# Attention's grouped-query blocks: the row of negative maxima multiplied for two key tiles at once, in four 32-row strips

**Profiler page.** One profiled execution on the slowest core, in us unless ns is written; L12 is line 12 of the kernel. 1 busy time (PEld: TensorE's weight loads), 2 busy tenths in 40 slices (PEclk: granted clock), 3 DMA queues, 4 the chain that ended last, 5 costly groups with the idle time before them and its releaser, 6 DMA issues. The chain is left out here.

```text
span 3049.8 us, 43153 instructions
## 1 busy us (share of the span) xinstructions
PE 2931.3 (96%) x15760; PEld 2202.7 (72%) x15760; DVE 2275.5 (75%) x3170; ACT 1330.0 (44%) x1911; POOL 1382.1 (45%) x833
## 2 busy tenths in 40 slices
PE   5999978999999999999999979999999999999997
PEld 3889865566666566666658858887888888887886
DVE  4445456788888888788778887776777768887788
ACT  3222233444444444444443455555555544433452
POOL 1233324677867767686732243333333144313520
PEclk7999989999999999999999989999999999999999
DMA  6232379524354332434147875447444587887883
GB/s 262 60 88 78 102 235 328 119 70 86 93 119 95 81 80 61 90 75 85 36 138 263 291 291 191 153 153 304 152 152 152 187 314 295 300 308 282 302 304 131
DMA packets 252013, 526.65 MB, mean 173 GB/s; under 512 B 35568, under 2 KB 110832, under 8 KB 240624
## 3 DMA queue, kind: packets, MB, share of 16 engines
q1 hardware_dynamic: 244080, 497.74, 50.6%
q10 hardware_dynamic: 7744, 26.41, 2.2%
HBM read 363.19 MB, written 160.76 MB: 172 GB/s over the span
## 5 line engine op out<-in xcount | busy, mean ns | idle before, releaser
L1368 DVE TENSOR_REDUCE h_mpart<-a_mx 128x1 f32<-128x512 f32 x920 | 537.4, 631 | 154.2 <-PE a_mx L1473 141.0
L1297 POOL TENSOR_TENSOR a_acc_p<-a_acc_p,a_pf 128x1024 f32<-128x1024 f32 x237 | 573.0, 2418 | 152.1 <-ACT a_pf L1348 121.6
L1348 ACT ACTIVATE a_pf<-o_y 128x1024 f32<-128x1024 f32 x432 | 442.1, 1027 | 381.6 <-PE o_y L1520 374.9
L2575 PE MATMUL f_bank<-slots,f_wx 128*128 128x512 f32 x2304 | 534.5, 392 | 14.2 <-DMA slots<-s_uc 8.7
L2583 PE MATMUL f_bank<-slots 128*128 128x512 f32 x2352 | 538.6, 390 | 3.2 <-DVE slots L2342 3.1
L2575 PEld LDWEIGHTS f_bank<-slots,f_wx 128*128 128x128 f32 x2304 | 436.4, 190 | 107.3 <-DMA slots<-s_uc 10.3
L2583 PEld LDWEIGHTS f_bank<-slots 128*128 128x128 f32 x2352 | 442.3, 188 | 96.3 <-DVE slots L2342 4.4
L2521 POOL TENSOR_TENSOR f_work<-raw_rows 128x512 f32<-128x512 f32 x160 | 220.5, 1380 | 381.4 <-DVE f_wx L2335 369.5
L2530 POOL TENSOR_TENSOR f_y<-f_y,raw_rows 128x1024 f32<-128x1024 f32 x72 | 197.2, 2739 | 342.3 <-DMA raw_rows<-in_w 342.3
L2356 DVE TENSOR_TENSOR f_work<-f_work,f_bank 128x512 f32<-128x512 f32 x256 | 174.2, 680 | 135.3 <-ACT f_work L2220 124.5
L573 PE MATMUL p_main<-win_hi,u_hi 128*128 128x512 f32 (+2 forms) x528 | 196.8, 373 | 15.2 <-PEq L75 14.4
(11 more groups left out here) (290 smaller groups left out, 5081.6 us busy)
## 6 DMA issues: line engine op xcount, KB each, us to landing
raw_rows<-s_hx SPq DMA_DIRECT2D x112, 512.0 KB, 4.2
f_y<-in_w SPq DMA_DIRECT2D x104, 512.0 KB, 5.4
raw_rows<-in_w SPq DMA_DIRECT2D x72, 512.0 KB, 6.1
raw_rows<-in_w SPq DMA_DIRECT2D x32, 1024.0 KB, 4.9
s_hx<-stream SPq DMA_DIRECT2D x128, 256.0 KB, 2.7
s_hx<-f_work SPq DMA_DIRECT2D x96, 256.0 KB, 2.0
raw_rows<-in_w_ada SPq DMA_DIRECT2D x8, 2048.0 KB, 9.0
low<-s_mix SPq DMA_DIRECT2D x32, 512.0 KB, 5.6
```

Source lines behind the costliest of these rows:

```text
L1297: nc.gpsimd.tensor_tensor(acc[:, :], left[:, :], pf[(b * KT + kt) % NPF][:, :], ALU.add).then_inc(added_p, 1)
L1348: nc.scalar.activation(pf[n % NPF][:, :], sc[n % 2][:, :], ACT.Exp, scale=SCALES[0 if is_mla(b) else 1]).then_inc(exped, 1)
L1368: nc.vector.reduce_max(mpart[b % 2][:, s + 4 * half, k:k + 1], bank(("pair", c), half)[:, 0:CHUNKS[k][1]], AX.X).then_inc(mx_read, 1)
L2575: mm = nc.tensor.matmul(by_pair(bank[:, m % 8, :]), w[:, k], x[s][:, :, k * P:(k + 1) * P], start=(k == 0 and j == 0), stop=(k == 3 and j ...
```

**Timings so far.**

- median of 3 runs: 3053.77 us
- the profiled execution: its time, its span: 3051.65 us, 3049.8 us
- granted TensorE clock, mean: 0.979
- PE busy over the span: 2931.3 us (96%)
- ACT busy over the span: 1330.0 us (44%)
- exponentials of 128x1024, L1348: x432, 1027 ns each
- ScalarE idle ahead of them until scores come: 374.9 us
- matmuls of the maxima row in GQA blocks, L1520: x432 in all, median 388 ns each
- eight copies of the row, L1160, at 1069.51 us: 5.86 us in SyncE's queue
- PE busy in 1046 to 1090 us (a GQA block): 44.00 of 44.00 us

**Reference program.**

```python
def block_attention(q, k, v, n_kv):
    ...
    def one_block(qblk):
        s = jnp.einsum('bqkgd,blkd->bkgql', qblk, k).astype(jnp.float32) * scale
        p = jax.nn.softmax(s, axis=-1).astype(v.dtype)
        return jnp.einsum('bkgql,blkd->bqkgd', p, v)
...
    mo = block_attention(mq, kv[0], kv[1], MLA_HEADS)
    go = block_attention(gq, kv[2], kv[3], GQA_KV_HEADS)
```

**Modification.** In GQA blocks (not in MLA blocks) the product with the row of maxima leaves the list of each tile. For an even tile kt it is made for kt and kt+1 together: four matmuls of 32 rows, which close the banks of kt and open those of kt+1. Before them TensorE waits until the exponentials of the tile before are done. The odd tile then adds its three products to banks already begun. The row of maxima therefore stands twice in each 64-row half, so SyncE makes 16 copies for a GQA block in place of 8, and the first row is laid by 16 small matmuls in place of 8.

```diff
+        LINES = 2
+        lines_of = lambda b: 1 if is_mla(b) else LINES
+        rows_set = lambda b: 16 * QT * sum(lines_of(i) for i in range(1, b + 1))
...
+                for n in range(lines_of(b)):
+                    for half, strip in enumerate(STRIPS):
+                        at = strip.start + (ROPE if is_mla(b) else 32 * n)
...
+                            sp.dma_start(raw(to[:, t * P:(t + 1) * P]), raw(turned[r:r + 1, :])).then_inc(row_set, 16)
...
-                    ops = ((gk_hh, q[:, 0]), (gk_hh, q[:, 1]), (gk_ll, q[:, 0]), (g.ones, max_row[b % NBLK]))
+                    ops = ((gk_hh, q[:, 0]), (gk_hh, q[:, 1]), (gk_ll, q[:, 0]))
+                begun = not is_mla(b) and kt % 2 == 1
+                ends = is_mla(b) or kt % 2 == 1
...
+                        mm = nc.tensor.matmul(sc[n % 2][:, half * QB:(half + 1) * QB], x[strip, k], y[strip, :],
+                                              start=(m == 0 and not begun), stop=(ends and m == len(ops) - 1), skip_group_check=True)
+                    if ends and m == len(ops) - 1:
                         mm.then_inc(scored, 1)
                     for at, c in spots:
                         if at == m + 1:
                             pair(c)
+                if not ends:
+                    maxima_of_two(b, kt)
+                for at, c in spots:
+                    if at > len(ops):
+                        pair(c)
+
+            def maxima_of_two(b, kt):
+
+                n = b * KT + kt
+                need(pe, exped, n)
+                if kt == 0:
+                    if b:
+                        pe.wait_ge(row_set, rows_set(b))
+                    else:
+                        pe.wait_ge(row_copied, 1)
+                for t in range(2):
+                    for half, strip in enumerate(STRIPS):
+                        rows = slice(strip.start + 32 * t, strip.start + 32 * (t + 1))
+                        mm = nc.tensor.matmul(sc[(n + t) % 2][:, half * QB:(half + 1) * QB], g.ones[rows, :].bitcast(F32R), max_row[b % NBLK][rows, :],
+                                              start=(t == 1), stop=(t == 0), skip_group_check=True)
+                    if t == 0:
+                        mm.then_inc(scored, 1)
```

More of the change, by code:

```diff
@@ L1053, in stage_attend @@
         ROW_AT = lambda b: 2 * BATCH - 1 if b >= NBLK else ADA_TURN - 1
-        rows_set = lambda b: 16 * QT * b
+        LINES = 2
+        lines_of = lambda b: 1 if is_mla(b) else LINES
+        rows_set = lambda b: 16 * QT * sum(lines_of(i) for i in range(1, b + 1))
         in_g_of = lambda h: 16 * (1 + LOADS_G * h)
@@ L1154, in move_row @@
                     sp.wait_ge(scored, KT * (b - 1))
[L1155 to L1160, removed]
+                for n in range(lines_of(b)):
+                    for half, strip in enumerate(STRIPS):
+                        at = strip.start + (ROPE if is_mla(b) else 32 * n)
+                        to = mq[b % NBLK][at:at + 1, R_HM, :] if is_mla(b) else max_row[b % NBLK][at:at + 1, :]
+                        for t in range(QT // 2):
+                            r = half * (QT // 2) + t
+                            sp.dma_start(raw(to[:, t * P:(t + 1) * P]), raw(turned[r:r + 1, :])).then_inc(row_set, 16)
             load_values(sp, g, 0, in_g)
@@ L1481, in lay_first_row @@
                 for r in range(2):
[L1482 to L1485, removed]
+                    for n in range(LINES):
+                        for s in range(4):
+                            col = 32 + (4 * r + s) * P - DH * r - 32 * n
+                            mm = nc.tensor.matmul(at[:, s * P:(s + 1) * P], mcol[:, col:col + P], g.minus_ident_r[:, :],
+                                                  start=(r == 0 and n == 0 and s == 0), stop=(r == 1 and n == LINES - 1 and s == 3), skip_group_check=True)
                 mm.then_inc(row_done, 1)
@@ L1508, in scores @@
                     q = gq[:, b % NBLK]
-                    ops = ((gk_hh, q[:, 0]), (gk_hh, q[:, 1]), (gk_ll, q[:, 0]), (g.ones, max_row[b % NBLK]))
+                    ops = ((gk_hh, q[:, 0]), (gk_hh, q[:, 1]), (gk_ll, q[:, 0]))
+                begun = not is_mla(b) and kt % 2 == 1
+                ends = is_mla(b) or kt % 2 == 1
                 for m, (x, y) in enumerate(ops):
[L1511 to L1517, removed]
+                    if kt == 0 and is_mla(b) and m == len(ops) - 1:
+                        pe.wait_ge(row_set, rows_set(b))
+                        pe.wait_ge(padded, PADS)
                     for half, strip in enumerate(STRIPS):
-                        w = x[strip, :].bitcast(F32R) if x is g.ones else x[strip, k]
-                        mm = nc.tensor.matmul(sc[n % 2][:, half * QB:(half + 1) * QB], w, y[strip, :], start=(m == 0), stop=(m == len(ops) - 1))
-                    if m == len(ops) - 1:
+                        mm = nc.tensor.matmul(sc[n % 2][:, half * QB:(half + 1) * QB], x[strip, k], y[strip, :],
+                                              start=(m == 0 and not begun), stop=(ends and m == len(ops) - 1), skip_group_check=True)
+                    if ends and m == len(ops) - 1:
                         mm.then_inc(scored, 1)
```

**Outcome.** The edit cost 1.3% of the run time.

The changed kernel takes 3095.67 us (median of 4 runs, 3090.65 to 3100.53) against 3054.55 us for the kernel before (4 runs beside it). The ratio is 1.0134, with a 95% interval of 1.0117 to 1.0151: 41 us slower. The profiled execution spans 3096.5 us; TensorE's mean granted clock is 0.980, before 0.979, so the clock has no part in it.

What follows compares the result with a forecast made beforehand. The prediction took TensorE to bound the kernel where the change acts. It summed -25 for saved slots, +33 for shape passages, +3 for the wait and +2 for row copies to 13 us slower, predicting 3066 us, range 3036 to 3082.

Steps and rivals of the forecast that it cites:

- TensorE bounds the kernel where the change acts: In a GQA block: TensorE is busy without a gap while ScalarE waits for scores.
- The new wait adds little more: Before the maxima's product in GQA blocks: 3 us, put on batches with only grouped-query pairs, where TensorE already waits at times.
- Four strips side by side save one slot of 0.23 us for each pair of tiles: Maxima's product in GQA blocks: one 0.23 us slot saved per two key tiles, 108 times, 25 us at most.
- The passages from 64 to 32 rows and back cost 0.3 to 0.4 us: Around the maxima's product: two shape changes per pair of tiles, 0.15 to 0.2 us each, 32 to 43 us in all.
- Row copies, 2 us in block 1: SyncE's queue: doubled row copies, 5.86 us more there, have time except in block 1, put at 2 us.

**Why the prediction was wrong.**

The prediction had the direction and missed the size: 12 us slower were forecast, 41 came, and 3095.67 us lies outside the range of 3036 to 3082. Five of its steps are judged here. Where a sum over eleven blocks is given, it is that of the grouped-query (GQA) blocks after the first one, from one trace of each kernel; the changed kernel took 38.9 us more in them.

- **"TensorE bounds the kernel where the change acts."** Right, but incomplete. TensorE's matmuls cover a GQA block without a gap. Yet with two pairs of score banks TensorE and ScalarE run in a ring: last product of a tile, 0.44 us, exponential 1.03, 0.05 back, then the products of the tile that uses the same banks. In the kernel before, four products and a half-width pair then took 0.92 us, so two tiles lay 2.44 us apart (1043.03 to 1045.47). ("Pairs" are the rough score products from which the maxima of later blocks are found.) TensorE already waited for exponentials there, so little slack was left for a new wait.

- **"The new wait adds little more", 3 us. This is the step that failed.** The wait for the exponentials of the tile before, put alone into the kernel before, made it 3081.4 us against 3052.9, a ratio of 1.0087 (1.0053 to 1.0121): 28 us by the medians, with an interval of 16 to 37, and 20.5 us in the eleven blocks. The prediction compared the average of two tiles, 2.6 us through ScalarE, with the 2.8 us that two tiles take where latent-attention (MLA) pairs fill in, and so put nothing there. What decides is the way from the odd tile's last product to the even tile's: 0.44 + 1.03 + 0.05, 1.52 us. With MLA pairs these products had stood 1.39 us apart, and the second GQA blocks, which hold such pairs, rose from 43.37 to 45.3 us with the wait alone. In the first batch of a block with GQA pairs two tiles took 2.79 us: 1.27 of TensorE's own work from the even tile's product to the odd one's, and the 1.52 after it.

- **Four strips side by side save one slot of 0.23 us for each pair of tiles, 25 us.** Right. With the four 32-row matmuls made twice in each place, the changed kernel took 27.6 us more (0.22 us for each set in the eleven blocks), and the gap behind it grew by 0.22 us.

- **The passages from 64 to 32 rows and back cost 0.3 to 0.4 us, 32 to 43 us in all.** Right in size. With 32-row strips in the order of before, the second GQA blocks rose by 0.35 us per product and the eleven blocks by 0.32 on average, 108 times which is 35 to 38 us; the timeline shows gaps of 0.32, 0.43 and 0.34 us around a product in place of three of 0.23. The gap of 0.33 us from which the prediction took its price is not proof of a passage, as 0.34 us also follows a plain stall (1057.20 to 1057.54 with the wait alone). The Trainium skill, in TensorEngine Tiling (Array Packing), Tiling Modes, says that a change of tiling mode drains the engine where a mere change of tile does not; the trace agrees, as the products on halves follow each other at 0.23 us where nothing holds them up, and the gaps around a 32-row product are longer. The 0.35 us is this kernel's measurement.

- **Row copies, 2 us in block 1.** The size was low and the place wrong. Sixteen copies in place of eight came late in the first GQA blocks of the second and third heads: 48.91 and 50.29 us, where the same blocks of later heads took 47.4. With one copy of the row and 64-row halves all of them took 46.9. That is 4.4 us; block 1 rose by 0.6 us more than its like. Laying the first row with 16 small matmuls took 3.67 us and not 1.97.

**The main cause, outright.** The change makes TensorE wait for ScalarE at every even tile, which costs 28 us by the medians and 20.5 of the 38.9 us in the eleven blocks when it is put alone into the kernel before. That is more than the strips' own balance of some 10 to 16 us (22 to 25 saved, 35 to 38 lost to passages), which the prediction had about right. With wait and order kept but the shape of before (64-row halves), the kernel took 3079.98 us, 25 above before (23.7 in the eleven blocks). The strips then add 16 us on top, by this balance and the late copies. That is one way through the kernels, and the parts may not be summed freely. With strips kept and the wait moved so that it no longer holds back the even tile, the time was 3101.98 us, no better than 3095.67 (38.8 and 38.9 us in the eleven blocks). The gaps at the passages fill the place that the wait leaves, and in the batch looked at two tiles take 2.76 us either way. So taking the wait out of the even tile's way doesn't rescue the change. That the strips would be slower than before with no new wait at all is argued from the 0.32 to 0.35 us that a detour loses and the 0.22 that it saves; no run shows it.

What stays open is the price of the order. With halves and the wait moved behind the even tile's product, 14 us above before remained, while waits for exponentials had risen by only 3.7 us. The trace shows 14.3 us more of waiting of the pairs for VectorE (25.4 against 11.1), since the odd tile's three products leave it 1.15 us where its two reductions take 1.29. That fits the size, but no run took this wait away, nor the moved wait on ScalarE.

**What to carry to other kernels.**

An engine that the profile shows as 96% busy can still be paced by a ring of two buffers: add the path from a tile's last product through the consumer back to the next product that must wait for it, and compare it with the distance of exactly these two products, not with an average over tiles, before moving any wait. A product shared by two tiles makes the first tile wait for the buffer of the second; here that alone cost 20 to 28 us. Count a detour into another array shape as 0.35 us in a kernel like this one and put it against the slots that it saves; here it would need to save two slots of 0.23 us in each detour, and it saved one.

**What the runs showed of the hardware that was not expected.**

- Four 32-row strips into four banks cost the same slot as two 64-row halves: doubling the set added 0.22 us to the gap behind it, for four more matmuls.
- In these runs the price of a detour into the 32-row shape did not depend on how many strips ran in it: the gaps were 0.32, 0.43 and 0.34 us with two strips, and 0.32, 0.44 and 0.34 with four.
- Behind a stall the two halves of a product start apart and stay so for a while: a group of two is then 0.50 us long and not 0.40, and a product made right after the stall is followed 0.34 us later and not 0.23, as at 1057.20 us and 1057.54 with the wait alone. A stall there cost 0.1 us more than the idle time that the trace puts down to it.
